# Dilated attention: values beside ones as 128 weight columns in a ring of five groups

## The edit

Each block of values in the ring is laid out as [values of head 0 | ones | values of head 1], 192 columns wide, and the ring shrinks from eight groups to five. A product uses 128 weight columns: [values 0 | ones] writes numerators and denominators of head 0 to bank 4, [ones | values 1] writes denominators and numerators of head 1 to bank 5. The products with a block of ones alone are gone. GpSimd writes the ones once a sequence. For the d1 tiles VectorE adds in four pieces of 64 partitions instead of two of 128, so that numerators land in one buffer and denominators in the other, and these additions stand ahead of the rotations and of the differential heads' scaling in its list. On TensorE the values of a slot that begins a tile come at the slot's end, after the side work.

```diff
@@ own_time
-        ns += 114 * (4 - b.c0 // 128) if b.kind == "df" else 56 * len(b.qs) + 216
+        ns += 114 * (4 - b.c0 // 128 if b.kind == "df" else len(b.qs))
...
-    vring = U16[:, 43072:47168].rearrange("p (g b e) -> p g b e", g=8, b=4)
+    vring = U16[:, 43072:46912].rearrange("p (g b e) -> p g b e", g=NVG, b=4)
...
+    def pool_value_ones(e, seq):
+
+        if seq == 0:
+            e.wait_ge(d_cs, 16)
+        else:
+            e.wait_ge(pe_o, 32)
+        e.memset(vring[:, :, :, 64:128].rearrange("p g b e -> p (g b) e"), 1.0).then_inc(pool_vo, 1)
...
         for q in b.qs:
             gn, place = value_block(b, q)
             for h in range(2):
-                X = pb[4][64 * h:64 * h + 64, :]
+                X = pb[4 + h]
...
-                e.matmul(out, lhsT=vring[:, gn % 8, place, 64 * h:64 * h + 64], rhs=P[:, h, q * 128:(q + 1) * 128],
-                         start=b.first and q == 0, stop=False, skip_group_check=True)
-        q0 = b.qs[0]
-        for h in range(2):
-            Y = pb[5][64 * h:64 * h + 64, :]
...
-            ins = e.matmul(out, lhsT=onesb[:], rhs=P[:, h, q0 * 128:512], start=b.first, stop=False, skip_group_check=True)
+                ins = e.matmul(out, lhsT=vring[:, gn % NVG, place, 64 * h:64 * h + 128], rhs=P[:, h, q * 128:(q + 1) * 128],
+                               start=b.first and q == b.qs[0], stop=False, skip_group_check=True)
...
-            if not s.after_turn:
+            late = any(b.first and b.kind != "df" for b in s.avs)
+            if not s.after_turn and not late:
                 for b in s.avs:
                     pe_values(e, b)
             if s.tt is not None:
                 pe_tile_turn(e, s.tt, c7)
             for a in s.side_b:
                 pe_side(e, seq, a, c2, c3)
+            if late:
+                for b in s.avs:
+                    pe_values(e, b)
...
-        if gn >= 8:
-            e.wait_ge(pe_av, GROUP_BATCH[gn - 8] + 1)
+        if gn >= NVG:
+            e.wait_ge(pe_av, GROUP_BATCH[gn - NVG] + 1)
...
-        e.copy(out=vring[:, gn % 8], in_=pt6).then_inc(act_vc, 1)
+        e.copy(out=vring[:, gn % NVG].rearrange("p b (t f) -> p b t f", f=64)[:, :, 0:3:2, :],
+               in_=pt6.rearrange("p j (t f) -> p j t f", f=64)).then_inc(act_vc, 1)
...
-        for h in range(2):
-            ins = e.tensor_tensor(out=xy[:, h, :].rearrange("p (r i) -> p r i", r=16),
-                                  in0=pb[4 + h].rearrange("p (r i) -> p r i", r=16),
-                                  in1=natural(acc[:, h, :], b.t, 512), op=ALU.add)
+
+        lo, hi = slice(0, 64), slice(64, 128)
+        for to, h, come in ((lo, 0, lo), (hi, 0, hi), (lo, 1, hi), (hi, 1, lo)):
+            k = 0 if to == lo else 1
+            ins = e.tensor_tensor(out=xy[to, h, :].rearrange("p (r i) -> p r i", r=16),
+                                  in0=pb[4 + k][come, :].rearrange("p (r i) -> p r i", r=16),
+                                  in1=natural(acc[come, k, :], b.t, 512), op=ALU.add)
```

More of the change, by code:

```diff
@@ L29 @@
 NWG = 4
+NVG = 5
 FFN_ORDER = [(c, tq) for tq in range(4) for c in range(NHEAD)] + [(c, tq) for c in range(NHEAD, NCH) for tq in range(4)]
@@ L488, in build_nc @@
     maskb = sb("maskb", [128, 5, 128], BF16)
-    onesb = sb("onesb", [128, 64], BF16)
     invf = sb("invf", [128, 2], F32)
@@ L609, in build_nc @@
     dve_hbt, dve_tt, dve_o, dve_fo = sem("dve_hbt"), sem("dve_tt"), sem("dve_o"), sem("dve_fo")
-    pool_t1, pool_add, pool_one = sem("pool_t1"), sem("pool_add"), sem("pool_one")
+    pool_t1, pool_add, pool_one, pool_vo = sem("pool_t1"), sem("pool_add"), sem("pool_one"), sem("pool_vo")
     pool_dv, pool_ds = sem("pool_dv"), sem("pool_ds")
@@ L1007, in pool_attention @@
                     pool_side_gate_up(e, side_no(seq, 0, c))
+            if i == 8:
+                pool_value_ones(e, seq)
             if i == 10:
@@ L1339, in pe_values @@
         e.wait_ge(act_vc, max(value_block(b, q)[0] for q in b.qs) + 1)
+        if b.u == 0 and b.kind == "d16" and b.t == 0:
+            e.wait_ge(pool_vo, b.seq + 1)
         for q in b.qs:
@@ L2129, in dve_attention @@
                 dve_cosine(e, s.item)
+            if s.ev is not None and s.ev.kind == "d1":
+                dve_tile_add(e, s.avs[-1])
             if s.rot is not None:
@@ L2135, in dve_attention @@
                 dve_tile_mix(e, s.tt)
[L2136 to L2140, removed]
+            if s.ev is not None and s.ev.kind == "d16":
+                dve_tile_y(e, s.avs[-1])
             if s.inv is not None:
@@ L2187, in _ @@
     def _(e):
-        e.memset(onesb[:], 1.0)
         e.memset(qrot[:], 0.0)
```

## The program it belongs to

```python
DIL_CONFIGS = ((128, 1), (512, 4), (2048, 16))

def dilated_branch(q, k, v, window, dilation):
    ...
    s = jnp.where(valid, s, -jnp.inf)
    m = jnp.max(s, axis=-1, keepdims=True)
    p = jnp.exp(s - m)
    denom = jnp.sum(p, axis=-1)
    o = jnp.einsum('brhnqk,brhnkd->brhnqd', p.astype(v.dtype), vb).astype(jnp.float32) / denom[..., None]
    lse = m[..., 0] + jnp.log(denom)
    ...

def dilated_attention(q, k, v):
    ...
    wts = jax.nn.softmax(jnp.stack(lses, axis=0), axis=0)
    out = jnp.sum(wts[..., None] * jnp.stack(outs, axis=0), axis=0)
    return out.astype(q.dtype)
```

## Where the time went without the edit

| | before |
|---|---|
| time, median of 3 runs | 2909.33 us (2907.0 to 3359.15) |
| profiled execution, its own time | 2909.46 us |
| its span, slowest core | 2907.9 us |
| PE (TensorE) busy | 2793.3 us, 96% |
| DVE (VectorE) busy | 1572.4 us, 54% |
| ACT (ScalarE) busy | 1091.1 us, 38% |
| POOL (GpSimd) busy | 860.0 us, 30% |
| share of PE in the chain that ended last | 85% |
| granted clock of this core | 0.99 |
| 64-column value products, busy | 62.5 us, 1200 of them |
| products with ones, busy | 55.1 us + 2.6 us, 288 + 16 of them |

### Profiler output for the unedited kernel

How to read it: one execution, slowest core, us unless ns; L and a number is a source line. 1 busy time by engine, 2 the same in 40 slices (tenths; PEclk the granted TensorE clock), 3 DMA queues, 4 the chain that set the end, 5 groups by cost and what they waited for, 6 DMA issues and landing times.

```text
span 2907.9 us, 55577 instructions; the slowest of 8 cores (2898.4 to 2907.9 us)
## 1 busy us (share of the span) xinstructions
PE 2793.3 (96%) x18080; PEld 1355.1 (47%) x18080; DVE 1572.4 (54%) x2467; ACT 1091.1 (38%) x1626; POOL 860.0 (30%) x1230
## 2 busy tenths in 40 slices
PE   5999999899999999998899999999999989999998
PEld 2444444444454545454444444454545445444444
DVE  3356435577776455555536778646464655234326
ACT  4211114645543434445414555344444345111114
POOL 0010010545544343534224555343443320010010
PEclk9999999999999999999999999999999989999999
DMA  8355163535465565575462334445334460021012
GB/s 217 71 87 108 46 131 119 145 82 133 109 167 119 151 171 150 157 194 155 130 202 71 102 92 127 120 125 170 100 115 144 132 204 33 30 66 37 8 59 116
DMA packets 116835, 341.11 MB, mean 117 GB/s; under 512 B 21808, under 2 KB 25520, under 8 KB 115248
## 3 DMA queue, kind: packets, MB, share of 16 engines
q0 software_dynamic: 68352, 207.14, 29.3%
q1 hardware_dynamic: 41040, 126.73, 13.3%
q10 hardware_dynamic: 7168, 3.68, 0.5%
HBM read 326.99 MB, written 75.50 MB: 138 GB/s over the span
## 4 chain that ended last, share of the span: by engine, by line
PE 85%; DVE 4%; issue 4%; ACT 2%; DMA 2%; POOL 1%; DVEq 0%; ACTq 0%; POOLq 0%; SPq 0%
PE pall L1150 10%; PE pall L1456 10%; PE pall L1158 10%; PE pall L1431 10%; PE pall L1440 9%; PE pall L1173 9%; PE pall L1230 8%; PE pall L1335 4%; PE pall L1385 3%; PE pall L1263 3%; PE pall L1235 2%; PE pall L1278 2%; PE pall L1350 2%; DMA x_sb<-w_mid 1%; PE pall L1300 1%
## 5 line engine op out<-in xcount | busy, mean ns | idle before, releaser
L1727 ACT ACTIVATE U<-pall 128x1024 bf16<-128x1024 f32 (+1 forms) x472 | 440.4, 933 | 403.4 <-PE pall L1263 311.2
L1675 ACT ACTIVATE U<-pall 128x512 f32<-128x512 f32 x176 | 105.1, 597 | 687.7 <-PE pall L1150 687.6
L1841 DVE TENSOR_TENSOR U<-U,pall 128x512 bf16<-128x512 f32 x176 | 121.1, 688 | 439.2 <-PE pall L1158 434.5
L1456 PE MATMUL pall<-x_sb 128*128 128x512 bf16 x1408 | 343.2, 380 | 12.5 <-ACT x_sb L1640 5.1
L1150 PE MATMUL pall<-hT,U 128*128 128x512 bf16 x1408 | 337.3, 383 | 5.1 <-DVE hT L1820 5.1
L1431 PE MATMUL pall<-x_sb 128*128 128x512 bf16 x1408 | 336.2, 382 | 5.0 <-DMA x_sb<-w_mid 5.0
L1158 PE MATMUL pall<-hT,U 128*128 128x512 bf16 x1408 | 334.3, 380 | 0.0
L1440 PE MATMUL pall<-x_sb 128*128 128x512 bf16 x1408 | 333.9, 380 | 0.2
L982 POOL TENSOR_TENSOR U<-U 128x512 bf16<-128x512 f32 x128 | 198.5, 1551 | 444.3 <-DVE U L1948 391.6
L1230 PE MATMUL pall<-hT,U 128*128 128x512 bf16 x1280 | 306.4, 380 | 1.1 <-DVE x_sb L2167 1.1
L1173 PE MATMUL pall<-U 128*128 128x512 bf16 x1408 | 307.3, 379 | 0.0
(11 more groups left out here) (136 smaller groups left out, 3487.7 us busy)
## 6 DMA issues: line engine op xcount, KB each, us to landing
x_sb<-w_mid POOLq DMA_DIRECT2D x528, 256.0 KB, 4.5
x_sb<-x_mid SPq DMA_DIRECT2D x53, 512.0 KB, 11.3
x_mid<-x_sb SPq DMA_DIRECT2D x44, 512.0 KB, 3.5
x_sb<-x SPq DMA_DIRECT2D x38, 512.0 KB, 9.8
w_mid<-U SPq DMA_DIRECT2D x66, 256.0 KB, 9.3
U<-w_mid POOLq DMA_DIRECT2D x66, 256.0 KB, 4.0
U<-w_in POOLq DMA_DIRECT2D x48, 256.0 KB, 4.2
y<-x_sb SPq DMA_DIRECT2D x16, 512.0 KB, 3.3
```

The costliest lines, as they stand in the source:

```text
L1456: ins = e.matmul(pb[2 + k % 2], lhsT=aTq[:, n % 8, b * 128:(b + 1) * 128], rhs=wdq[:, n % 6, dh * 512:(dh + 1) * 512], start=c == grp[0], ...
L1727: e.activation(out=PT[:, b.n % 4, :, lo:hi], in_=pall[:, 0:2, lo:hi], func=AF.Exp, scale=0.125).then_inc(act_e, 1)
L1841: e.tensor_tensor(out=aT[:, c % 8, tq * 512:(tq + 1) * 512], in0=sg[:, k, :], in1=pb[2 + k], op=ALU.mult).then_inc(dve_aT, 1)
```

## A guess before measuring

TensorE was taken to set the pace, busy 50.00 of 50.00 us in a stretch of the dilated stage. From 2909 us, 24 saved on products and 5 added for stalls gave 2890 us, range 2870 to 2914.

## Measured

Slower: a run takes 0.51% more time than it did.

| | before | after |
|---|---|---|
| time, median | 2909.33 us | 2923.84 us |
| ratio to before, 95% interval | | 1.0051 [1.0031, 1.007] |
| span of the profiled execution, slowest core | 2907.9 us | 2919.6 us |
| PE busy | 2793.3 us | 2773.8 us |
| DVE busy | 1572.4 us | 1633.3 us |

The change costs 14.5 us, 0.5%, and the interval lies above 1. Executions in which one die of the chip was slower, up to 3414.72 us, occur with both kernels and are not in the ratio.

What follows compares the result with a forecast made beforehand.

Steps and rivals of the forecast that it cites:

- What TensorE's products for a batch would save: TensorE, dilated stage: 0.12 to 0.22 us saved in each of 152 batches, 18 to 33 us, middle 24.
- the step to 64-column weights: TensorE before the change: switching to 64-column weights makes the eight 512-column products ahead cost about 0.1 us more.
- What an addition over 64 partitions costs: VectorE, d1 tiles: 683 ns, as over 128; four per tile, 2.73 us instead of 1.37, 44 us more over 32 tiles.
- What of it reaches TensorE: Of VectorE's 44 us more, some 5 us should appear as TensorE stalls, since side products wait for VectorE too.
- VectorE's mean load of 80%: VectorE in the dilated stage: busy 40.02 of 50.00 us before, lifted by the additions from 80% to near 90%.
- the room that the late first products would give them: Dilated stage: late first products give VectorE's additions most of a slot; before, they were waited for hardly at all.
- The way to the other side: VectorE's queue delays masks, reciprocals, side products; 44 us reach TensorE nearly whole, about 2929 us; no chance of its own.
- The late first products and the ring: Late products give additions most of a slot; five groups should not bind, last readers being well over a slot before rewrite.

## Afterwards

### Why the prediction was wrong

The forecast was a gain of 19 us, to 2890 us with a range of 2870 to 2914; the kernel got slower, 2923.84 us against 2909.33.

- **What TensorE's products for a batch would save: right, as far as it was measured.** The forecast put the saving at 18 to 33 us, middle 24. With the two changes to VectorE's additions undone (two pieces of 128 partitions, behind the rotation) and the rest of the change kept, the kernel took 2886.34 us, 22.9 below the one before, and TensorE was busy 2766.0 us instead of 2793.3. The late first products, the moved side work and the ring are in this number. That kernel leaves out the exchange of halves which the new layout needs, so its time cannot be had as it stands. Also right was that the step to 64-column weights cost about 0.1 us on the products ahead of it: they took 1.82 us and now take 1.73. The Trainium skill, "TensorEngine Tiling (Array Packing)", Key Properties, says that a change of tiling mode drains TensorE. By that rule the 0.09 us are the drain, and the trace agrees that such a step takes time.
- **What an addition over 64 partitions costs: right.** It was taken as 683 ns, as over 128; it took 687. VectorE got 46.9 us more of additions, 44 forecast.
- **What of it reaches TensorE: wrong, the step that failed.** "Some 5 us of such stalls" was the term. No row gave the 5; behind it stood VectorE's mean load of 80%, that the additions had hardly been waited for, and the room that the late first products would give them. In fact VectorE's part cost 37.5 us (2923.84 less 2886.34), more than the rest of the change saved, and idle TensorE in 610 us of the two dilated stages rose from 5.8 to 34.8 us. The late first products did not give enough room: value products waited 12.6 us for the additions, where they had waited 0.4, and the side FFN's down products waited 13.5 us for VectorE instead of 4.7. A mean load hides that one slot now gives VectorE 2.79 us of additions on top of its mask, its rotation and a side eviction. The doubling by itself, with the additions in their old place, cost 16.1 us (2902.47 against 2886.34), three times the term; of the waits that came with it the value products' wait for the additions is the largest, 9.7 us where there was none.
- **The place of the additions in VectorE's list: left out of the forecast.** The forecast has no term for it. Put back behind the rotation, still in four pieces, the kernel took 2902.47 us, 21.4 less than changed and 6.8 below the kernel before. With the additions ahead, the rotation comes 2.8 us later, GpSimd's addition that needs it starts beside VectorE's next mask, and that mask takes 2.18 us instead of about 0.7, the next rotation 1.64 instead of 0.68. Over the whole kernel masks and rotations took 19.7 us longer with the additions ahead. The Trainium skill, "SBUF — State Buffer", Who interferes with whom, says that a VectorE instruction with two inputs in SBUF contends with a GpSimd instruction that reads SBUF, and that the order of issue decides which of the two is blocked. By the same section of the Trainium skill one with at most one SBUF input, outside the modes that use both ports, does not contend. The trace agrees on both: masks and rotations (two SBUF inputs) ended 0.55 us after GpSimd's instruction did, and the additions (one input in PSUM) took 2.79 us with it beside them and without.
- **The way to the other side.** The strongest rival named beside the forecast was that VectorE's queue would hold masks, reciprocals and side products up, the 44 us would come out nearly whole, and the time would be 2929 us. The engine was right and the time was near, but the sum that gave it was not what happened: the doubling alone cost 16.1 us, and the other 21.4 of the 37.5 came with the order, which the rival does not name. Taken the other way round, the order alone cost 11.2 us and the doubling on top of it 26.4; either way neither is nearly all of it. That 2929 lies near 2923.84 is in part luck.
- **The late first products and the ring.** That the late products help was right: with them early again the kernel took 22.0 us more than the one before, where the changed kernel took 14.5 more. The ring of five groups was not tried by itself; with it in place and VectorE's part undone the kernel was 22.9 us faster than before, so no large cost of it shows.

The main cause of the outcome is VectorE's part of the change: four additions instead of two, and these ahead of the rotation. The two together cost 37.5 us and outweigh the 22.9 us that the rest gains. That most of the order's 21.4 us went through GpSimd's overlap with masks and rotations is inferred: VectorE was busy 20.1 us longer by it, but no run takes the overlap away alone. The place of ScalarE's swap, which waits for the late rotation, matters less: with the swap moved to the end of ScalarE's slot the kernel was still 10.2 us above the one before, and the 4.53 us wait of TensorE was still there.

### What to carry to other kernels

When an in-order engine is at 80%, do not spread added work over the mean; look at the slot in which it lands and at who waits there. Before an operation is moved ahead of another, look at what starts when the delayed one ends, on other engines too: here the old order kept GpSimd beside additions from PSUM, which took 2.79 us with it and without, and the new one put it beside masks in SBUF, which went from 0.68 to 2.18 us. A saving on TensorE that is paid with twice the instructions on VectorE should be priced with both. Here the four additions back behind the rotation, with all else of the change kept, make a kernel of 2902.47 us, a ratio of 0.9983 [0.9971, 0.9995] to the one before: a small gain instead of a loss.

### What the runs showed of the hardware

A mask of VectorE (both inputs in SBUF) takes 0.68 us alone and 2.18 us when it starts 0.3 us after a GpSimd addition of 1.94 us: it does not slow down in proportion, it is held until GpSimd has ended and needs 0.55 us from there. All 37 masks and rotations of over 1 us that started inside a GpSimd addition or product ended 0.54 to 0.56 us behind it.

An addition from PSUM and SBUF takes VectorE as long over 64 partitions as over 128: 687 and 683 ns for 512 columns.

A wait also costs at TensorE's clock. Busy time and granted clock (third from the right) of the changed kernel around the 4.53 us wait that ended at 675.39:

```profile
670.00:675.00 5.00, 0.86 (x4) 0.20 (x2) 5.00 (x4) 2.00 (x3) 3.96 (x4) 0.78 0.04 12
673.00:674.00 1.00, 0.00 (x0) 0.00 (x0) 1.00 (x2) 0.00 (x0) 0.76 (x1) 0.50 0.00 0
...
677.00:678.00 1.00, 1.00 (x10) 0.95 (x9) 0.57 (x1) 0.00 (x0) 0.00 (x0) 0.50 1.34 213
...
679.00:680.00 1.00, 1.00 (x10) 0.23 (x8) 1.00 (x1) 0.00 (x0) 0.00 (x0) 0.67 0.00 0
680.00:682.00 2.00, 2.00 (x18) 1.02 (x13) 1.43 (x3) 1.50 (x2) 0.00 (x0) 1.00 0.00 0
```

The clock fell to its lower level, 1.2 GHz, during the wait (0.50 from 673 to 674) and came back to 2.4 GHz between 679 and 680. The four products at 675.39 took 1.87 us; the four at 680.30 took 1.03:

```profile
680.30 1.03 PE L1459 MATMUL pall<-x_sb 128*128 128x512 bf16 x4
```

The second sequence has the same wait of 4.53 us, which ended at 1647.65. From 670 to 680 TensorE was busy 5.47 us and from 1645 to 1655 7.35 us, both at a mean granted clock of 0.66, where the kernel before has 1.00 over both stages. By estimate, 0.34 of these 12.8 us were lost to the clock, some 4 us. Where the order was undone, the wait at the first of these places was 1.83 us and the clock there stayed at 1.00.
